# One program without a barrier for the own and the state stage of a hybrid RWKV-7/convolution trunk, with the own x normalised by halves of its columns

### Which function is being tuned?

```python
h = rmsnorm(x, pre_g)                       # sum of squares, root, reciprocal, scale
p = h @ w_in                                # 1024 x 3712, one combined projection
ps = token_shift(p[..., :N_SHIFT], mu)      # r, k, v, z_r, two LoRA inputs
w_log = -softplus(-(w0 + tanh(wd) @ w_up)) - 0.5
a = sigmoid(a0 + ad @ a_up)
# per head of 64 channels, over all 4096 tokens, one after the other:
state = state * w_t + (state @ -kk_t) (kk_t * a_t) + v_t k_t
y_t = state @ r_t
y_rwkv = (group_norm(y) + bonus) * silu(z_r)
c = causal_depthwise_conv(u * sigmoid(gt), dw_w, dw_b)   # 31 taps
y_conv = silu(layer_norm(c)) * silu(z_c)
x = x + rmsnorm(concat(y_rwkv, y_conv) @ w_out, post_g)
```

### What does the change do?

Both stages become one block: each engine's own stage is followed by its state stage without a barrier or a clearing of semaphores, and waits on single semaphores guard the buffers that both use. The constants of the state stage are loaded at the start. The first block of 256 tokens is made ready inside the own stage: ScalarE writes its high part after own unit 15 and its squares after unit 17, VectorE computes its reciprocal root after unit 18, and its low part stands first in VectorE's state stage. TensorE first forms the high-x terms of its first two units and then their low-x terms. In the own stage, root, reciprocal, scaling, split and the first two units go by halves of 272 columns, a root of a constant is computed ahead of the squares, the tanh is written in place, four taps instead of six are computed between two units, and the preparation of the next stage's weights stands at other units (`PREFIX_*`).

The diff with changes of indentation left out, cut to its core:

```diff
-TAPS_A_UNIT = 6
+PREFIX_LOADED = (2, 3, 4, 5, 9, 10, 11, 12)
+PREFIX_HIGH = (4, 5, 6, 7, 11, 12, 13, 14)
+PREFIX_LOW = (5, 6, 7, 8, 12, 13, 14, 15)
+TAPS_A_UNIT = 4
...
@@ own_phase
-        def prefix_after(o, first_o):
+    def side(h):
+        return slice(h * HB, (h + 1) * HB)
 
-            kb = (o - first_o) // 2
-            return [kb] if o >= first_o and (o - first_o) % 2 == 0 and kb < KB else []
+    def prefix_at(o, places):
+        return [kb for kb, at in enumerate(places) if at == o]
@@ own_phase, sync
+        sp.dma_start(first.shapes[:, P:], inp["consts"][:, P:]).then_inc(first.c_loaded, 16)
+        sp.dma_start(first.small[:], inp["state_consts"]).then_inc(first.c_loaded, 16)
+        sp.dma_start(first.lup[0:LORA, :], inp["w_up"][0]).then_inc(first.c_loaded, 16)
+        sp.dma_start(first.lup[LORA:P, :], inp["a_up"][0]).then_inc(first.c_loaded, 16)
...
-            for o in range(units - 4, units - 1):
-                store(o)
             sp.wait_ge(plo_ready, KB)
             sp.dma_start(first.x0, inp["x_seen"][0:RB, :].rearrange("(j p) d -> p j d", p=P)).then_inc(first.n_loaded, 16)
-            store(units - 1)
-            for b in range(2):
-                sp.wait_ge(mix_stored[b], 16 * ((len(OWN_SHIFTED) + 1 - b) // 2))
+        for o in range(units - 4, units):
+            store(o)
@@ own_phase, scalar
+        act.wait_ge(setup, 1)
+        act.activation(eps[:, 1:2], eps[:, 0:1], ACT.Sqrt)
...
-            act.activation(rsb[:].rearrange("p (h t) -> p h t", h=2), pss[:, :, 0:HB], ACT.Sqrt, scale=1.0 / D, bias=eps[:]).then_inc(std_ready, 1)
-            for kb in range(KB):
-                act.wait_ge(xs_ready, kb + 1)
-                act.activation(xhi[:, kb], xt[:, kb], ACT.Copy).then_inc(hi_ready, 1)
-                if kb == 1:
-                    split(0)
-                if kb == 5:
-                    split(1)
+        for h in range(2):
+            act.activation(rsb[:, side(h)], pss[:, h, 0:HB], ACT.Sqrt, scale=1.0 / D, bias=eps[:, 0:1]).then_inc(std_ready, 1)
+        split(0)
+        for h in range(2):
+            for kb in range(KB):
+                act.wait_ge(xs_ready, h * KB + kb + 1)
+                act.activation(xhi[:, kb, side(h)], xt[:, kb, side(h)], ACT.Copy).then_inc(hi_ready, 1)
+                if h == 0 and kb == 5:
+                    split(1)
...
+            if o == units - 5:
+                act.wait_ge(first.x_loaded, 16)
+                act.activation(first.xhi[:, 0], first.xt[:], ACT.Copy).then_inc(first.hi_ready, 1)
+            if o == units - 3:
+                act.wait_ge(first.n_loaded, 16)
+                for j in range(2):
+                    act.activation(first.x0[:, j], first.x0[:, j], ACT.Square, accum_out=first.ss[:, 0, j:j + 1]).then_inc(first.ss_ready, 1)
@@ own_phase, vector
-            v.wait_ge(std_ready, 1)
-            ch.link(v.reciprocal(rsb[:], rsb[:]))
+        for h in range(2):
+            v.wait_ge(std_ready, h + 1)
+            ch.link(v.reciprocal(rsb[:, side(h)], rsb[:, side(h)]))
             v.wait_ge(f_loaded, 16)
             for kb in range(KB):
-                v.scalar_tensor_tensor(xt[:, kb], xt[:, kb], first.gcol[:, kb:kb + 1], rsb[:], MUL, MUL).then_inc(xs_ready, 1)
+                part = xt[:, kb, side(h)]
+                v.scalar_tensor_tensor(part, part, first.gcol[:, kb:kb + 1], rsb[:, side(h)], MUL, MUL).then_inc(xs_ready, 1)
             for kb in range(KB):
-                v.tensor_tensor(xlo[:, kb], xt[:, kb], xhi[:, kb].bitcast(F32), SUB).then_inc(lo_ready, 1)
+                v.tensor_tensor(xlo[:, kb, side(h)], xt[:, kb, side(h)], xhi[:, kb, side(h)].bitcast(F32), SUB).then_inc(lo_ready, 1)
...
+            if o == units - 2:
+                v.wait_ge(first.ss_ready, 2)
+                v.wait_ge(first.c_loaded, 16 * 4)
+                ss = first.ss
+                ch.link(v.tensor_scalar(ss[:, 0], ss[:, 0], 1.0 / D, RMS_EPS, MUL, ADD))
+                rsqrt_small(v, ch, ss[:, 0], ss[:, 1], ss[:, 2])
+                for j in range(2):
+                    v.tensor_scalar(first.diag[:, j], cst("ident"), ss[:, 1, j:j + 1], None, MUL).then_inc(first.rs_ready, 1)
@@ own_phase, tensor
+        for h in range(2):
             for o in range(2):
                 pe.wait_ge(whi_ready, o + 1)
                 pe.wait_ge(wlo_ready, o + 1)
-                products(o, (0, 2), 0, 1)
+                products(o, (0, 2), 0, 1, (h,))
             for o in range(2):
-                products(o, (1,), 0, 1).then_inc(pj_filled, 1)
+                last = products(o, (1,), 0, 1, (h,))
+                if h == 1:
+                    last.then_inc(pj_filled, 1)
...
-        ctx.close()
-        clear_after(nc, sems)
@@ state_phase, vector
+        v.wait_ge(hi_ready, 1)
+        v.wait_ge(first.own_filled, own_units)
+        v.tensor_tensor(xlo[:, 0], xt[:], xhi[:, 0].bitcast(F32), SUB).then_inc(lo_ready, 1)
             v.memset(W[:], 1.0).then_inc(setup, 1)
...
-            v.wait_ge(hi_ready, 1)
-            v.tensor_tensor(xlo[:, 0], xt[:], xhi[:, 0].bitcast(F32), SUB).then_inc(lo_ready, 1)
@@ state_phase, tensor
+            if s == first_slot + 2:
+
+                pe.wait_ge(hi_ready, 1)
+                for o in range(2):
+                    yield from unit(0, o, (0, 2), 0, 1)
+                pe.wait_ge(lo_ready, 1)
+                for o in range(2):
+                    yield from unit(0, o, (1,), 0, 1)
...
-            early = projections(first_slot + 2)
-            for _ in range(2 * 3 * KB):
-                next(early)
-
+        pe.wait_ge(first.own_mixed, len(OWN_SHIFTED) - 1)
+        for s in slots[:3]:
+            slot(s)
+        pe.wait_ge(first.own_mixed, len(OWN_SHIFTED))
             pe.wait_ge(setup, 3)
             pe.wait_ge(zeroed, 1)
-            for s in slots:
+        for s in slots[3:]:
                 slot(s)
@@ hybrid_kernel
-        with ExitStack() as own:
-            own_phase(nc, shapes(own, OWN_CONSTS, "own"), inp, mix_dram, first)
-        state_phase(nc, shapes(ctx, STATE_CONSTS, "state"), inp, mix_dram, yc_dram, first, out)
+        state = state_phase(nc, ctx, inp, mix_dram, yc_dram, first, out)
+        own = own_phase(nc, ctx, inp, mix_dram, first)
+        block = ctx.enter_context(nc.Block())
 
+        @block.sync
+        def _(sp):
+            own[0](sp)
+            state[0](sp)
...
```

More of the change, by code:

```diff
@@ L171, in rsqrt_small @@
         pass
[L174 to L188, removed]
 def bc(col, n):
@@ L438, in _ @@
[L438 to L457 removed]
+                k = u - U_ZC
@@ new lines, in gpsimd, with low, vector @@
+    def gpsimd(pool):
+        def low(o):
+            st = o % W_STAGES
+            pool.wait_ge(whi_ready, o + 1)
+            pool.tensor_tensor(wlo[:, st], wst[:, st], whi[:, st].bitcast(F32), SUB).then_inc(wlo_ready, 1)
+        low(0)
+        low(1)
+        low(2)
+        for o in range(3, units):
+            low(o)
+    def vector(v):
+        ch = Chain(v, vch)
+        v.memset(eps[:, 0:1], RMS_EPS).then_inc(setup, 1)
+        for h in range(2):
+            v.wait_ge(std_ready, h + 1)
+            ch.link(v.reciprocal(rsb[:, side(h)], rsb[:, side(h)]))
@@ new lines, in taps @@
+        def taps(k):
+            g = glu(k)
+            a = acc[:, k]
+            v.wait_ge(glu_ready, k + 1)
+            if k:
+                v.wait_ge(conv_ready, k)
+            marks = [ch.mark(v.tensor_scalar(a, g[:, tap0:tap0 + OWN], wcv[:, k, 0:1], first.cols[:, 0, k:k + 1], MUL, ADD)),
+                     ch.mark(v.tensor_scalar(odd[:], g[:, tap0 + 1:tap0 + 1 + OWN], wcv[:, k, 1:2], None, MUL))]
+            for t in range(2, TAPS):
+                to = a if t % 2 == 0 else odd[:]
+                ch.wait(marks[t % 2])
+                marks[t % 2] = ch.mark(v.scalar_tensor_tensor(to, g[:, tap0 + t:tap0 + t + OWN], wcv[:, k, t:t + 1], to,
+                                                              MUL, ADD))
+                if t % TAPS_A_UNIT == 0:
+                    yield
+            ch.wait(max(marks))
+            v.tensor_tensor(a, a, odd[:], ADD).then_inc(conv_ready, 1)
@@ new lines, in vector, with tensor, products, unit @@
+        for _ in pieces:
+            pass
+    def tensor(pe):
+        def products(o, terms, first_term, last_term, sides=(0, 1)):
+            st, b = o % W_STAGES, o % 2
+            for h, (lo, hi) in enumerate(columns(OWN_ORDER[o])):
+                if h not in sides:
+                    continue
+                for kb in range(KB):
+                    for n in terms:
+                        if o == 0:
+                            pe.wait_ge(lo_ready if n == 1 else hi_ready, h * KB + kb + 1)
+                        w, x = ((whi, xhi), (whi, xlo), (wlo, xhi))[n]
+                        last = pe.matmul(pj[:, b, h, 0:hi - lo], w[:, st, kb], x[:, kb, lo:hi], start=kb == 0 and n == first_term,
+                                         stop=kb == KB - 1 and n == last_term)
+            return last
```

(186 more changed lines are left out.)

2744 lines of the change are left out of this document (1270 added, 1474 removed).

### Where does the old version spend its time?

One profiled execution on the slowest core, in us unless ns is written; L12 is line 12 of the kernel. 1 busy time (PEld: TensorE's weight loads), 2 busy tenths in 40 slices (PEclk: granted clock), 3 DMA queues, 4 the chain that ended last, 5 costly groups with the idle time before them and its releaser, 6 DMA issues.

```text
span 1354.6 us, 68655 instructions; the slowest of 8 cores (1330.9 to 1354.6 us)
## 1 busy us (share of the span) xinstructions
PE 1219.9 (90%) x30884; PEld 1080.0 (80%) x30884; DVE 867.3 (64%) x1965; ACT 718.8 (53%) x1676; POOL 598.4 (44%) x880
## 2 busy tenths in 40 slices
PE   3989755999999999999999999998999999998897
PEld 3978755888888888888888888897888898986563
DVE  3896245675867676766657565667666667655542
ACT  4223223665666666565556565666666566534421
POOL 1534226635353646454544545353536364441211
PEclk8989967998999999999999999999999999998999
DMA  5524221101010101020101011011111111006001
GB/s 150 177 67 162 75 69 63 37 33 47 23 66 4 66 4 66 4 66 4 66 4 66 4 66 35 35 35 35 35 35 65 36 52 49 4 10 228 3 24 40
DMA packets 20626, 71.41 MB, mean 53 GB/s; under 512 B 3568, under 2 KB 4208, under 8 KB 18288
## 3 DMA queue, kind: packets, MB, share of 16 engines
q1 hardware_dynamic: 20336, 67.04, 14.6%
HBM read 61.79 MB, written 5.24 MB: 49 GB/s over the span
## 4 chain that ended last, share of the span: by engine, by line
PE 59%; DVE 11%; ACT 8%; issue 5%; POOL 2%; DMA 1%; SPq 1%; DVEq 0%; ACTq 0%; POOLq 0%
PE b_acc L1686 25%; PE b_bank L1790 5%; PE b_bank L1805 5%; PE b_bank L1774 5%; DVE b_X_V L1545 3%; PE b_bank L1852 2%; ACT b_xT L867 2%; PE b_acc L1717 2%; PE b_bank L1876 2%; PE b_acc L1705 2%; PE b_bank L1818 1%; PE b_bank L1890 1%; PE b_bank L1992 1%; ACT b_k_mod L985 1%; PE b_bank L1909 1%
## 5 line engine op out<-in xcount | busy, mean ns | idle before, releaser
L1686 PE MATMUL b_acc<-b_x_hi,b_w_hi 128*128 128x256 f32 x1152 | 341.4, 296 | 18.9 <-DVE b_x_lo L1267 17.1
L1686 PE MATMUL b_acc<-b_x_hi,b_w_lo 128*128 128x256 f32 x1152 | 341.5, 296 | 0.5 <-issue 0.5
L1686 PE MATMUL b_acc<-b_x_lo,b_w_hi 128*128 128x256 f32 x1152 | 341.0, 296 | 0.0
L1686 PEld LDWEIGHTS b_acc<-b_x_hi,b_w_hi 128*128 128x128 f32 x1152 | 222.9, 194 | 26.1 <-DVE b_x_lo L1267 17.3
L1686 PEld LDWEIGHTS b_acc<-b_x_hi,b_w_lo 128*128 128x128 f32 x1152 | 222.6, 193 | 5.0 <-issue 0.5
L1686 PEld LDWEIGHTS b_acc<-b_x_lo,b_w_hi 128*128 128x128 f32 x1152 | 222.8, 193 | 4.6
L902 ACT ACTIVATE b_keep<-b_raw,b_mu 128x256 f32<-128x256 f32 x144 | 73.2, 509 | 286.5 <-DVE b_raw L1355 285.4
L1133 POOL COPY b_carry<-b_raw 128x1 f32<-128x1 f32 x144 | 34.8, 242 | 305.4 <-ACT b_raw L903 304.7
L1201 POOL TENSOR_TENSOR b_k_mod<-b_k_mod,b_mix 128x512 f32<-128x512 f32 x32 | 40.8, 1274 | 174.8 <-DVE b_log_W L1522 171.6
L1355 DVE TENSOR_TENSOR b_raw<-b_acc,b_rs 128x256 f32<-128x256 f32 x144 | 60.1, 417 | 89.7 <-PE b_acc L1686 84.2
L1790 PEld LDWEIGHTS b_bank<-b_U,b_L_T 32*32 32x32 f32 x8192 | 82.0, 106 | 34.0 <-issue 11.1
(11 more groups left out here) (219 smaller groups left out, 2893.2 us busy)
## 6 DMA issues: line engine op xcount, KB each, us to landing
b_xT<-in_xT_seen SPq DMA_DIRECT2D x16, 1024.0 KB, 4.8
b_xT<-in_x_seen SPq DMA_DIRECT2D x15, 1024.0 KB, 5.4
a_w<-in_w_units SPq DMA_DIRECT2D x20, 512.0 KB, 6.4
b_mix<-in_w_prefix SPq DMA_DIRECT2D x8, 576.0 KB, 5.7
b_ow<-in_w_out SPq DMA_DIRECT2D x4, 1024.0 KB, 11.4
a_xT<-in_xT_own SPq DMA_DIRECT2D x4, 544.0 KB, 8.7
own_mix<-a_mix SPq DMA_DIRECT2D x8, 256.0 KB, 2.0
b_x_own<-in_x_own SPq DMA_DIRECT2D x1, 2048.0 KB, 19.6
```

The source lines that it names most:

```text
L1686: last = pe.matmul(pj[g % 2], w[:, kb, cs], x[:, m % 2, kb], start=kb == 0 and n == 0, stop=kb == KB - 1 and n == 2)
```

### How long did it take before?

| what | value |
|---|---|
| median of 3 runs | 1359.01 us (1354.32 to 1364.12) |
| the profiled execution: time, span of its slowest core | 1356.39 us, 1354.6 us |
| spans of the eight cores | 1330.9 to 1354.6 us |
| mean granted TensorE clock, share of full speed, by core | 0.945 to 0.969; 0.959 on the slowest |
| TensorE busy | 1219.9 us (90%) |
| VectorE, ScalarE, GpSimd busy | 867.3 (64%), 718.8 (53%), 598.4 us (44%) |
| the chain that ended last, by engine | PE 59%, DVE 11%, ACT 8%, issue 5%, POOL 2% |

### What did the forecast say?

The prediction took TensorE to bound most of the 36 later slots, which keep their work. It summed 23 + 3 + 4 = 30 us, 1359 less 30: 1329 us, with 8 chances in 10 for 1316 to 1344 us.

### Faster or slower?

Change in run time: -2.7%.

The changed kernel takes 1323.24 us (median; 1320.22 to 1324.3), beside 1358.49 us of the kernel before: 0.9734 of its time, 95% interval 0.9695 to 0.9773, so about 36 us or 2.7% less.

The account below looks back on a forecast made before the run.

Parts of the forecast that it names:

- 23 us where the two stages meet: Where own and state stage meet: third unit's products at about 170 us instead of 193.13 us, 23 us saved.
- 3 us at the start: Start of the own stage: TensorE starts about 6 us sooner, but only about 3 us are kept.
- 4 us in the middle of the own stage: Between 80 and 120 us: four taps instead of six return most of TensorE's 5.6 us, say 4.
- The gain is kept to the end: State stage: time won in the first 200 us should reach the end almost whole; the 36 later slots keep their work.
- a lower clock in the long state stage: Rival: granted clock 3% lower over TensorE's 1220 busy us, 37 us, time 1366 us; held unlikely, slower by over 1% 0.02.
- a filling of the pipeline that takes the gain back: Rival, after 200 us: filling held by something the earlier start doesn't move, smaller gain; called more likely, no chance of its own.
- kept half for VectorE's unchanged work: Start: VectorE has the same work up to the last low part, ending at 41.6 us, so about 3 of 6 us stay.

### Why was the prediction right, and where its steps missed?

The prediction was 1329 us, 30 us under 1359, as a sum of 23 us where the two stages meet, 3 us at the start and 4 us in the middle of the own stage. Measured were 1323.24 us and, on the median core, 32.4 us less. The direction and the largest term held; the two small terms were both off, and that their errors nearly cancel is luck.

**The main cause is what lay between the two stages.** From the last own mix to the first `b_raw` of the state stage (VectorE's first read of its projected products) it took 29.2 us before and 5.25 after, so 24 of the 32.4 us, where I had forecast 23. It isn't one cost:

- With the pause alone put back (end of the block, wait for the stores, clearing of the semaphores) the gap grew by 8.6 us: TensorE stood for 6.7 us, and then worked at a granted clock of 0.50 (1.2 GHz) for 5 us, 24 products instead of 46.
- With only the making of the first block put back into the state stage it grew by 5.8 us.
- With both and the late loads of the constants it grew by 18.2 us, 3.8 more than the two alone. In that kernel's trace VectorE stands 6.5 us waiting for the constants, on the path to the root's steps. Pause and first block without late constants weren't run together, so those 3.8 us are given to the constants by the trace and not by a run. Taken core by core the median gaps shift these shares by up to 0.6 us (8.7, 5.4 and 18.6).
- The other 5.7 us of the 24 are a matter of the queue. Before, a load of 1024 KB was issued at 164.83 us and the last store behind it, which landed 6.2 us after its issue instead of 2.0, and the clearing began only at 172.0 us, 8.5 us after the end of the last mix. With just the new places for the weights (and four taps) in the kernel before, that load went out ahead of the last store, the clearing began 2.5 us after the last mix and the gap shrank by 4.4 us, with the pause in place; the rest, 1.3 us, stays open. My prediction counted the pause as a whole and didn't see that the places of the weights set its length.

**The gain is kept to the end, as forecast.** Between the cores' median of the first `b_raw` and that of the end of the span lie 1153.7 us before and 1153.8 after. In six further kernels that differ only at the start, in the own stage or where the stages meet, this lies between 1150.3 and 1161.7 us, so this shows that the gain isn't taken back as a whole, and no more exactly than that. The rivals of the prediction were a lower clock in the long state stage, 37 us, and a filling of the pipeline that takes the gain back. The first falls: TensorE's mean granted clock rose, from 0.945 to 0.969 before to 0.968 to 0.978 after. The second falls for any large part of the gain, as the measured times also differ by 35 us. The pause, behind which the clock stood at 1.2 GHz, is gone, and so are most of the long waits of the own stage.

**The step at the start missed: 3 us forecast, 0.3 found.** I took the first product as the measure (it came 6 us earlier, as forecast) and kept half for VectorE's unchanged work. From the root's start to the tanh of the third unit it took 32.99 us before and 32.66 after. With full width again and the rest of the start as changed it took 31.49 us: the early table load, with what else changed there, is worth 1.5 us and the halves cost 1.2.

My reason for keeping half, VectorE's unchanged work up to the last low part of `x`, was wrong: that part ended 18.4 us after the root's start instead of 22.9, and the first unit's tanh hardly followed (25.6 us after the root's start instead of 25.8). TensorE held it. It started early, waited 3.37 us for the second unit's low weight, which my sum didn't have, and then worked at a low clock: from the first product to the first tanh the mean granted clock was 0.69 to 0.76 on six cores, and there the whole took 32.6 to 33.0 us; on the two cores with 0.82 it took 31.6 us, hardly more than full width.

With that weight split first the wait was gone and the first tanh came 1.2 us earlier, and then nothing was left of it at the third unit's: 32.91 us. Two things took it. VectorE's eight scalings of the first half grew from 5.01 to 7.11 us beside GpSimd's two subtractions, so that ScalarE had to wait for VectorE before its tanh; and TensorE, waiting 2.57 us for that tanh, came back at 1.2 GHz on six cores. On the two cores where the clock stayed at 1.00 the stretch took 31.45 us. So where the slow clock stayed away the halves cost nothing, but on no core did they gain.

The Trainium skill, "SBUF — State Buffer", section "Who interferes with whom", says that a VectorE instruction with two SBUF inputs and a GpSimd one that reads SBUF exclude one another, the later one waiting for the whole of the other. The traces agree: GpSimd's subtraction takes 2.34 us in one place and 4.36 in another, and in the kernel before a tap that starts within a subtraction takes 2.88 us where its neighbours take 0.74. The Trainium skill, "ScalarE: Activation LUTs", section "What ACT_TABLE_LOAD costs", gives about 1283 ns for the table load itself; the trace shows 1.28 us.

**The step in the middle was too small: 4 us forecast, 7.1 found.** Four taps and the new places, put alone into the kernel before, brought the last own mix from 162.9 to 155.8 us, and the stretch from the third unit's tanh to that mix from 111.55 to 104.35 us. The waits of TensorE for VectorE between 45 and 120 us fell from 6.2 to 1.6 us on the slowest core, and from 6.5 to 2.4 on the median core. The slowest core of the kernel before:

```profile
PE a_pj L539 <- DVE b_conv_glu L508: 3.7, 2, 3.1
PE a_pj L539 <- DVE b_conv_silu_z L512: 2.5, 1, 2.5
```

and of the changed kernel:

```profile
PE b_banks L545 <- DVE b_conv_silu_z L509: 1.6, 2, 0.8
```

(us in total, times, longest). On the median core the waits alone give about the 4 us of the forecast. What I left out is the clock behind them. The windows of the kernel before (length, then busy us and instructions of PE, PEld, DVE, ACT and POOL, granted clock, DMA share, GB/s):

```profile
80.00:90.00 10.00, 8.42 (x47) 7.00 (x45) 9.89 (x11) 1.66 (x2) 3.36 (x2) 1.00 0.36 118
90.00:100.00 10.00, 8.48 (x25) 6.72 (x26) 10.00 (x13) 2.20 (x2) 2.50 (x1) 0.66 0.11 46
```

Most products here belong to the four own units that have 24 products of 512 columns each; the other sixteen have 48 of up to 272. The wait of 3.1 us ends at 91.52 us, and for 6 us behind it the products start 0.43 us apart instead of 0.23, at 1.2 GHz, so 14 of them take 2.8 us longer:

```profile
91.52 0.77 PE L539 MATMUL a_pj<-a_x_hi,a_w_hi 128*128 128x512 f32 x1 [3.10 <-DVE b_conv_glu L508]
...
95.50 0.63 PE L539 MATMUL a_pj<-a_x_hi,a_w_hi 128*128 128x512 f32 x1
...
97.86 0.40 PE L539 MATMUL a_pj<-a_x_hi,a_w_hi 128*128 128x512 f32 x1
```

Six cores of the kernel before have this wait (3.08 to 3.11 us), and the clock fell behind it on each. In the changed kernel six cores still wait once for 2.15 to 2.65 us, near 98 us, and it fell behind that on five; the slowest core, whose lines stand above, is one of the two without it. The median clock between 80 and 120 us rose from 0.89 to 0.96.

By these reads the own stage gained 0.3 us at the start and 8.1 in the middle (from 111.55 to 103.44 us in the changed kernel), where 3 and 4 us were forecast. Of the 8.1, 7.1 to 7.2 belong to the taps and places; the last 0.9 us are not given to one part.

### What carries over to other kernels?

Where two stages meet, read the gap as a chain: what the queue still has to land, what the next stage makes before its first product, when its constants come, and the slow clock after the pause. Here the pause itself was a good third of it, and the early making of the first block, one large load moved out from ahead of the last store and, by the trace, the early constants made the rest. Judge a change to the start of a stage by the second or third unit's end, not by the first product: the head start can be spent before it counts. A wait of TensorE of 2 to 3 us in a full stage can be worth almost twice its length, since on most cores a slow clock came behind it. Read such a wait on every core before you trust the slowest one: here the changed kernel's slowest core had none, and six of the eight did.

### What did the runs show of the hardware?

- After 6.7 us without a product TensorE's granted clock was 0.50 for the next 5 us (24 products of 256 columns instead of 46). After a wait of 3.1 us the mean from 90 to 100 us was 0.66, and 14 products took 2.8 us longer. After a wait of 2.57 us, the same on all cores, it fell to 0.50 on six cores and stayed at 1.00 on two.
- A 256 KB store issued 0.4 us behind a 1024 KB load on the same queue landed 5.4 to 7.1 us after its issue on the eight cores; issued 5 us or more behind such a load it took 2.0 us.
- VectorE's work with two inputs in SBUF grows beside GpSimd's: eight scalings of 128x272 took 3.39 us with GpSimd idle, 5.01 us beside one subtraction of 128x1024 and 7.11 us beside two.
- Clearing 30 to 36 semaphores one by one on SyncE took 2.2 to 2.6 us (158.2 to 160.4 us with the pause alone put back, 172.0 to 174.5 us in the kernel before), with all engines waiting.
